# Hybrid trunk with mixture of experts: the delta rule's norm and transposes moved, branch C's gates a half unit later, the experts' tables, first gather and end rewritten

### Which function is being tuned?

```python
for l in range(DEPTH):                       # DEPTH = 2
    xn = rmsnorm(h, norm_mix[l])
    (aq, ak, av, bq, bk, bv, cx, cg, dq, dk, dv, dz, dbeta, da) = split_in_proj(xn @ w_in[l])
    o_a = diff_attention(...); o_b = moba_attention(...)
    o_c = rglru_mixer(...)                   # width-4 conv, two gates of 8 groups of 64, a scan, gelu
    o_d = gated_deltanet_mixer(...)          # below
    y_br = einsum('bsnw,nwd->bsnd', branches, w_branch[l])
    gates = sigmoid(einsum('bsd,dne->bsne', xn, w_gate[l]) + b_gate[l])
    h = h + sum(gates * y_br, axis=2) @ w_out[l]
    xn = rmsnorm(h, norm_ffn[l])
    h = h + (swiglu(xn, ...) if l % 2 == 0 else moe_swiglu(xn, ...))
return rmsnorm(h, norm_final)

def gated_deltanet_mixer(...):
    ...
    o = chunk_gated_delta_rule(q, k, v, g, beta)
    o = rmsnorm(o, norm_g) * silu(z)         # the norm that the change splits
    return o

def moe_swiglu(x, w_router, w1, w3, w2):
    top_v, top_i = top_k(x @ w_router, 2)
    top_p = softmax(top_v)
    gates = sum(one_hot(top_i, 8) * top_p[..., None], axis=-2)
    return sum(gates[..., e:e+1] * swiglu(x, w1[e], w3[e], w2[e]) for e in range(8))
```

### Which lines change?

- Delta rule: the five last VectorE operations of `d_o` become a step of their own in two parts (`d_norm`): part 0 one half unit later, part 1 ahead of the first attention item. The transposes of its output (`d_oT`) move from ahead of attention item 2 to behind item 11 and from banks 4 and 7 to banks 2 and 3; item 2 no longer waits for them.
- Branch C: `c_gates` and what follows move one half unit on.
- Experts' tables: `extra_pass`, called once in each of six chunks of pass 0, becomes one call of `extra_passes` for all six in chunk 7.
- First gather: done, multiplied by the gain and split in two halves (`gather_first`, `xsel_gain_first`, `xsel_hi_first`, `xsel_lo_first`), the counts in another bank; one more weight unit is split ahead of the first pass.
- End: the number of passes is loaded ahead of the loop over passes 3 to 7; what follows the passes stands as `final` in both branches of the test for extra passes. It leaves out the split of an extra pass's input; the last scatter goes by token tile first, and the squares of the final norm are taken in halves.

The diff, cut:

```diff
@@ -124,14 +125,15 @@
               ("inv_out", 0), wait, ("inv_in", 0), wait, wait]
     for r in range(LEVELS - BASE):
         chain += [("inv_p", r), ("inv_x", r)]
-    chain += [("d_v0", 0), ("d_s", 0), ("d_ks", 0), ("d_v1", 0), ("d_o", 0)]
+    chain += [("d_v0", 0), ("d_s", 0), ("d_ks", 0), ("d_v1", 0), ("d_o", 0), ("d_norm", 0)]
 
     attn = [[("attn", i)] for i in range(ATTN + 3)]
     last_a = ATTN // 2 - 1 + 3
...
-    attn.insert(2, [("d_oT", 0)])
+    attn[0].insert(0, ("d_norm", 1))
+    attn[11].append(("d_oT", 0))
     attn += [[("at_oT", 1)]]
 
     at_half = {}
@@ -142,8 +144,8 @@
 
     put(3, ("lambdas", 0))
     put(4, *[("c_conv", tap) for tap in range(TAPS)])
-    put(8, ("c_gates", 0), ("c_gelu_arg", 0), ("c_gelu_arg", 1), ("c_gated", 0))
-    put(11, ("c_gelu_tanh", 0), *[("c_decay", m) for m in range(NB)])
+    put(9, ("c_gates", 0), ("c_gelu_arg", 0), ("c_gelu_arg", 1), ("c_gated", 0))
+    put(12, ("c_gelu_tanh", 0), *[("c_decay", m) for m in range(NB)])
     for g in range(3):
         put(2 * (U_D + 2 + 2 * g), *[("d_conv", TAPS * g + tap) for tap in range(TAPS)])
     put(17, ("d_tanh", 0), ("d_silu", 0))
@@ -717,7 +719,8 @@
 
                 def d_oT(_):
                     pe.wait_ge(S["d_out_ready"], 1)
-                    to_features(dtmp, (4, 7), S["d_oT_psum"])
+                    pe.wait_ge(S["at_s_taken"], 8)
+                    to_features(dtmp, (2, 3), S["d_oT_psum"])
 
                 def attn(i):
...
@@ -736,7 +739,6 @@
                         pe.wait_ge(S["at_w_ready"], i - 1)
                         if i == 2:
                             pe.wait_ge(S["d_u_ready"], 4)
-                            pe.wait_ge(S["oD_ready"], TT)
                         else:
                             pe.wait_ge(S["at_t_ready"], i - 2)
...
@@ -1065,7 +1067,7 @@
                     from_psum(b, (2, 3), (S["at_oT_psum"], 2 * b))
 
                 def d_oT(_):
-                    from_psum(3, (4, 7), (S["d_oT_psum"], 0))
+                    from_psum(3, (2, 3), (S["d_oT_psum"], 0))
 
                 def stage(m):
...
@@ -1415,14 +1417,19 @@
                     o.step(dve.tensor_reduce(ss[:, 0:8], sq.rearrange("p t h d -> p (t h) d"), AX, ALU.add),
                            S["o_ss_ready"])
 
-                    dve.wait_ge(S["z_tanh"], 1)
+                def d_norm(part):
+
+                    v = TMPD.rearrange("p t h d -> p (t h) d")
                     z2 = zt[:, :, :].rearrange("p t d -> p (t d)")
-                    o.run(dve.scalar_tensor_tensor(z2, dusel.rearrange("p t h d -> p (t h d)"), 1.0,
-                                                   z2, ALU.add, ALU.mult))
-                    dve.wait_ge(S["o_rs_ready"], 1)
-                    o.step(dve.tensor_scalar(rtmp[:, 0:8], rstd[:, 0:8], 0.5, None, ALU.mult))
-                    v = TMPD.rearrange("p t h d -> p (t h) d")
-                    o.step(dve.tensor_tensor(v, v, bc_row(rtmp[:, 0:8], 8), ALU.mult))
+                    o.settle()
+                    if part == 0:
+                        dve.wait_ge(S["z_tanh"], 1)
+                        o.run(dve.scalar_tensor_tensor(z2, dusel.rearrange("p t h d -> p (t h d)"), 1.0,
+                                                       z2, ALU.add, ALU.mult))
+                        dve.wait_ge(S["o_rs_ready"], 1)
+                        o.step(dve.tensor_scalar(rtmp[:, 0:8], rstd[:, 0:8], 0.5, None, ALU.mult))
+                        o.run(dve.tensor_tensor(v, v, bc_row(rtmp[:, 0:8], 8), ALU.mult))
+                        return
                     o.step(dve.tensor_tensor(v, v, par_of("d_norm").unsqueeze(1).to_broadcast([P, 8, P]), ALU.mult))
                     o.step(dve.tensor_tensor(v, v, z2.rearrange("p (n d) -> p n d", n=8), ALU.mult),
...
@@ -1929,23 +1940,24 @@
                     e = p + 1
                     while e < EXPERTS and alike(p, e):
                         e += 1
+                    if e == EXPERTS:
+                        eng.wait_ge(S["table_ready"], 2)
+                        total = total_of()
                     if e - p > 1:
                         with eng.Fori(p, e) as r:
                             body(r)
                     else:
                         body(p)
                     p = e
-                eng.wait_ge(S["table_ready"], 2)
-                total = total_of()
-                with eng.If(total > EXPERTS):
+                with eng.If(total < EXPERTS + 1):
+                    final(total)
+                with eng.Else():
                     with eng.Fori(EXPERTS, PASSES) as r:
                         with eng.If(r < total):
                             body(r)
                         with eng.Else():
                             eng.nop()
-                with eng.Else():
-                    eng.nop()
-                return total
+                    final(total)
 
             def load_total(eng):
                 extra = eng.value_load(table_i[0:1, PASSES + 2:PASSES + 3], min_val=0, max_val=EXTRA)
...
@@ -2068,8 +2082,8 @@
                           ).then_inc(S["rank_psum"], 1)
 
                 def counts():
-                    pe.matmul(psum[7][:, 0:8], ones, m[:, 0, :], start=True, stop=False)
-                    pe.matmul(psum[7][:, 0:8], ones, m[:, 1, :], start=False, stop=True).then_inc(S["rank_psum"], 1)
+                    pe.matmul(psum[5][:, 0:8], ones, m[:, 0, :], start=True, stop=False)
+                    pe.matmul(psum[5][:, 0:8], ones, m[:, 1, :], start=False, stop=True).then_inc(S["rank_psum"], 1)
 
                 def gather(p, heavy):
 
@@ -2079,9 +2093,20 @@
                         at = k * s
                         for t in range(TT):
                             last = pe.matmul(psum[6 + at // 512][:, at % 512:at % 512 + s],
-                                             (h if first(p) else xs)[:, t, k * P:(k + 1) * P], sel[:, t, 0:s],
+                                             xs[:, t, k * P:(k + 1) * P], sel[:, t, 0:s],
                                              start=(t == 0), stop=(t == TT - 1))
                     last.then_inc(S["gather_psum"], 1)
+
+                def gather_first():
+
+                    pe.wait_ge(S["sel_ready"], 1)
+                    for f in range(2):
+                        for k in range(4):
+                            for t in range(TT):
+                                last = pe.matmul(psum[6 + f][:, k * LIGHT:(k + 1) * LIGHT],
+                                                 h[:, t, (4 * f + k) * P:(4 * f + k + 1) * P], sel[:, t, 0:LIGHT],
+                                                 start=(t == 0), stop=(t == TT - 1))
+                        last.then_inc(S["gather_psum"], 1)
 
                 def scatter(t, e):
 
...
@@ -2115,6 +2140,8 @@
                         elif b == 1:
                             pe.wait_ge(S["unit_lo"], splits_to(p, place))
                         for k in range(KD):
+                            if first(p) and c == 0 and i == 0 and j == 0 and k % 4 == 0:
+                                pe.wait_ge(S["xsel_lo_ready"], k // 4 + 1)
                             last = pe.matmul(out, x_st[a][:, k, :], w[b][:, k, :], start=(j == 0 and k == 0),
                                              stop=(j == len(products) - 1 and k == KD - 1))
                     last.then_inc(S[used[i]], 1)
...
@@ -2189,18 +2217,19 @@
                                 pe.wait_ge(S["xs_ready"], TT)
                             gather(p + 1, next_heavy(p))
 
-                total = passes(pe, body, lambda: load_total(pe))
-                pe.wait_ge(S["xsel_lo_ready"], total + 1)
-                turn(-1, total)
-                for c in (-2, -1):
-                    down(c, total, end=True)
-                pe.wait_ge(S["y_ready"], total * 2)
-                pe.wait_ge(S["selT_ready"], total)
-                for m in range(2):
-                    for t in range(TT):
-                        pe.matmul(last_bank(t, m), selgT[:, t * P:(t + 1) * P],
-                                  yexp[:, m * 512:(m + 1) * 512], start=True, stop=True
-                                  ).then_inc(S["scat_psum"], 1)
+                def final(total):
+                    turn(-1, total)
+                    for c in (-2, -1):
+                        down(c, total, end=True)
+                    pe.wait_ge(S["y_ready"], total * 2)
+                    pe.wait_ge(S["selT_ready"], total)
+                    for t in range(TT):
+                        for m in range(2):
+                            pe.matmul(last_bank(t, m), selgT[:, t * P:(t + 1) * P],
+                                      yexp[:, m * 512:(m + 1) * 512], start=True, stop=True
+                                      ).then_inc(S["scat_psum"], 1)
+
+                passes(pe, body, lambda: load_total(pe), final)
 
...
@@ -2297,14 +2328,19 @@
                         act.activation(yexp[:, m * 512:(m + 1) * 512], psum[4 + m][:, :],
```

(183 more changed lines are left out.)

45 lines of the change are left out of this document (25 added, 20 removed).

### Where does the old version spend its time?

The page is one execution under the profiler, slowest core; times in us unless marked ns, Lnnn a source line. Parts: engine busy times, 40 slices in busy tenths (PEclk is TensorE's granted clock), DMA queues, the critical chain, the costliest instruction groups (busy, mean ns, idle before and its releaser), DMA issues.

```text
span 1935.0 us, 34472 instructions
## 1 busy us (share of the span) xinstructions
PE 1826.0 (94%) x13336; PEld 1701.1 (88%) x13336; DVE 1531.6 (79%) x1912; ACT 1175.8 (61%) x1408; POOL 42.8 (2%) x35
## 2 busy tenths in 40 slices
PE   6999989989998999989998989999999999999997
PEld 6999979989998899978988789988888888988885
DVE  6886566855556787567769989899998989999996
ACT  4643356434434544445447666687887878887874
POOL 0010100000000000000000000000000000000000
PEclk9999989989999999989999999999999999999998
DMA  6436234454543444423567989899999999999994
GB/s 247 162 122 192 97 119 143 164 224 179 194 151 109 154 138 151 162 99 125 181 254 282 388 333 361 331 386 391 413 409 413 395 411 396 409 421 394 413 406 178
DMA packets 104902, 507.69 MB, mean 262 GB/s; under 512 B 16080, under 2 KB 32720, under 8 KB 57552
## 3 DMA queue, kind: packets, MB, share of 16 engines
q1 hardware_dynamic: 97392, 502.54, 67.3%
q10 hardware_dynamic: 7392, 3.54, 0.7%
HBM read 502.63 MB, written 3.41 MB: 262 GB/s over the span
## 4 chain that ended last, share of the span: by engine, by line
PE 32%; DVE 14%; issue 5%; ACT 1%; DVEq 0%; POOL 0%; POOLq 0%; ACTq 0%
PE banks_all L2118 16%; DVE wm_lo L2424 9%; PE banks_all L2163 6%; PE banks_all L2133 3%; PE banks_all L2148 2%; PE banks_all L2081 2%; PE banks_all L815 1%; PE banks_all L561 1%; PE banks_all L2093 1%; PE banks_all L796 1%; DVE w_lo L1165 1%; DVE acts L2436 1%; DVE work_c L1503 0%; DVE hm L2453 0%; DVE xm L2408 0%
## 5 line engine op out<-in xcount | busy, mean ns | idle before, releaser
L2424 DVE TENSOR_TENSOR wm_lo<-ring,wm_hi 128x2048 fp32r<-128x2048 f32 x322 | 729.9, 2286 | 4.8 <-ACT wm_hi L2225 4.5
L2225 ACT ACTIVATE wm_hi<-ring 128x2048 fp32r<-128x2048 f32 x322 | 604.7, 1910 | 11.3 <-DMA ring<-moe_units 8.9
L1165 DVE TENSOR_TENSOR w_lo<-raw,w_hi 128x1024 fp32r<-128x1024 f32 x208 | 257.1, 1244 | 140.3 <-ACT w_hi L853 139.7
L2118 PE MATMUL banks_all<-wm_hi,xm 128*128 128x256 f32 x2016 | 290.7, 290 | 21.7 <-DVE xm L2408 21.7
L2118 PEld LDWEIGHTS banks_all<-wm_hi,xm 128*128 128x128 f32 x2016 | 266.9, 194 | 42.8 <-ACT wm_hi L2225 16.4
L853 ACT ACTIVATE w_hi<-raw 128x1024 fp32r<-128x1024 f32 x208 | 217.6, 1052 | 108.0 <-PE banks_all L796 35.3
L2118 PE MATMUL banks_all<-wm_lo,xm 128*128 128x256 f32 x1792 | 257.9, 287 | 11.6 <-DVE wm_lo L2424 11.4
L2118 PEld LDWEIGHTS banks_all<-wm_lo,xm 128*128 128x128 f32 x1792 | 234.2, 194 | 17.0 <-DVE wm_lo L2424 16.3
L561 PE MATMUL banks_all<-x_hi,w_hi 128*128 128x256 f32 x1088 | 164.5, 295 | 0.9 <-ACT x_hi L423 0.9
L561 PE MATMUL banks_all<-x_lo,w_hi 128*128 128x256 f32 x1088 | 156.7, 288 | 0.4 <-DVE x_lo L431 0.4
L561 PE MATMUL banks_all<-x_hi,w_lo 128*128 128x256 f32 x1088 | 155.6, 287 | 0.0
(11 more groups left out here) (375 smaller groups left out, 2350.6 us busy)
## 6 DMA issues: line engine op xcount, KB each, us to landing
ring<-moe_units SPq DMA_DIRECT2D x336, 1024.0 KB, 7.8
raw<-mix_units SPq DMA_DIRECT2D x208, 512.0 KB, 3.8
work_c<-dense_units SPq DMA_DIRECT2D x16, 1024.0 KB, 4.8
raw<-dense_units SPq DMA_DIRECT2D x12, 1024.0 KB, 4.8
dcv<-dense_units SPq DMA_DIRECT2D x5, 1024.0 KB, 4.8
h<-x SPq DMA_DIRECT2D x2, 512.0 KB, 4.0
gates<-cdiag SPq DMA_DIRECT2D x2, 512.0 KB, 8.1
flat_u<-work_e ACTq DMA_DIRECT2D x2, 512.0 KB
```

Source lines behind the costliest of these rows:

```text
L1165: o.run(dve.tensor_tensor(w_lo[pair_of(u)][cut], raw[u % MIX_SLOTS][cut], w_hi[pair_of(u)][cut].bitcast(F32), ALU.subtract), S["unit_lo"])
L2118: last = pe.matmul(out, x_st[a][:, k, :], w[b][:, k, :], start=(j == 0 and k == 0), stop=(j == len(products) - 1 and k == KD - 1))
L2225: act.activation(pair_at(p, place)[0], slot_at(place), ACT.Copy).then_inc(S["unit_hi"], 1)
L2424: dve.tensor_tensor(b, slot_at(place), a.bitcast(F32), ALU.subtract).then_inc(S["unit_lo"], 1)
```

### What were the times without the change?

| | before |
|---|---|
| median of 3 runs | 1933.44 us (1932.86 to 1934.67) |
| the profiled execution, its own time | 1936.89 us |
| its span in the profile | 1935.0 us |
| TensorE busy | 1826.0 us, 94% |
| VectorE busy | 1531.6 us, 79% |
| ScalarE busy | 1175.8 us, 61% |
| mean granted TensorE clock | 0.975 |
| HBM read | 502.63 MB |

### What was predicted before the run?

TensorE was taken to bound the mixers and the heavy pass, VectorE pass 0 of the experts. Terms 16 + 6 + 6.5 + 1 + 5 = 34.5 us, taken as 32, gave 1901.5 us, range 1893 to 1912.

### Faster or slower?

Run time went down by 1.1%.

| | before | changed |
|---|---|---|
| median | 1934.06 us (1932.86 to 1937.87) | 1912.23 us (1910.36 to 1916.68) |
| runs | 4 | 4 |
| profiled execution, its own time | 1936.89 us | 1910.36 us |
| its span | 1935.0 us | 1908.2 us |
| mean granted TensorE clock | 0.975 | 0.982 |

The ratio of the changed kernel to the one before is 0.9892 (95% interval 0.9878 to 0.9907): 1.1% or 21.8 us faster by the medians, where 32 us were forecast. The two profiled executions lie 26.5 us apart in their times and 26.8 in their spans, more than the medians, since that of before took longer than its median and that of the changed kernel is the shortest of its four; the size is taken from the medians, and the traces are used for where the time lies.

A forecast was written before the change was run, and what follows sets the result against it.

The forecast's parts named there:

- the price of the delta part: Ahead of attention's first transpose in each layer: taking the delta output's copy out of the way saves 8 us, 16 in all.
- The clock: Behind TensorE's long wait ahead of attention: a granted clock of 0.60 costs some 3 us more, within the 8 us a layer.
- Branch C's gates: In each layer's mixers: half a unit ahead of the gates, 2.9 us of matmuls, saves 3 us with clock kept, 6 in all.
- The tables: In pass 0 of the experts, bound by VectorE: six calls of 10.2 us become 3.5 us batched, saving 6.5 us.
- The first gather: At the experts' first gather: doing it in halves gives 1 us.
- The end: After the last loop: loading the count ahead and falling into the last part saves 4 us, the earlier squares 1.
- The 2.5 us taken off for waits uncovered by others: On the whole sum: a removed wait often uncovers the next, so 34.5 us was lowered to 32.

### Why was the prediction right in its direction and wrong in its size?

**The main cause.** The kernel became 21.8 us faster because TensorE and VectorE lost four stretches on the path to the end. Undoing one part at a time gave, by the ratios to the kernel before and in brackets by the medians: branch C's gates a half unit later 6.4 us (7.7), the extra passes' tables in one call 4.8 us (5.5), the delta rule's part 2.7 us (4.9), the count loaded ahead of the loop and the last part without a join 1.9 us (3.2). These are 15.8 us by the ratios and 21.3 by the medians; only for the gates are the 95% intervals clear of each other, and for the other three the rows of the traces carry the price. The first gather in halves is too small for the times to show; by the rows it gave 0.9 us. The largest single part is the gates: by the traces the lead over the kernel before grows by 3.7 us in layer 0 and by 4.8 in layer 1.

**The step that failed: the price of the delta part.** The prediction took 8 us for each layer from TensorE's stall of 7.07 us ahead of attention's first transpose and the slow clock behind it, and said that attention's own softmax would leave 1 to 3 us of it. In the changed kernel 7.22 us are left, in both layers, and the half clock that sets in during them lasts 10.2 us as before. With the part put back alone the kernel took 1917.10 us against 1912.23, and in the attention of layer 0 TensorE's waits are 11.4 us in sum with the part put back and 9.6 with the new order, in layer 1 11.7 and 9.9: the term was forecast at 16 us and is worth 3 to 5.

Why: a wait was removed behind which another stood that is as long in the new order. TensorE runs through its list ahead of VectorE. VectorE works its own list in order, and between the delta rule's last matmuls and item 0's scores it had, in the changed order as in the old, the five operations of the norm (5.1 us), GpSimd's inverse root in the midst of them (VectorE idle for 1.53 us) and the splits of weights; item 0's scores begin at 237.22 us, when TensorE, since 237.0, has only the transpose of item 0's weights before it. These rows of the changed kernel's VectorE show the end of the norm and the beginning of item 0, and the last one the operation that TensorE waited for:

```profile
234.70 1.23 DVE L1433 TENSOR_TENSOR gates<-gates,par 128x1024 f32<-128x1024 f32 x1
235.97 1.23 DVE L1434 TENSOR_TENSOR gates<-gates,zt 128x1024 f32<-128x1024 f32 x1
237.22 0.42 DVE L1458 SCALAR_TENSOR_TENSOR sm<-banks_all,con 128x256 f32<-128x256 f32 x1
...
240.20 1.23 DVE L1167 TENSOR_TENSOR w_lo<-raw,w_hi 128x1024 fp32r<-128x1024 f32 x1 [1.89 <-ACT w_hi L855]
...
243.81 0.35 DVE L1473 SCALAR_TENSOR_TENSOR sm<-sm,small 128x128 f32<-128x128 f32 x1
```

The one order that tells the queue apart from everything else is the one with the norm moved, on VectorE alone, behind attention items 1 and 2: same operations, same half units. There the wait ahead of the first transpose is 0.42 us and the kernel takes 1904.34 us, 9.3 us less than the changed one by the ratios. So the stall is set by what stands ahead of item 0 on VectorE, and the trace before could have said so. These rows of it show TensorE's last matmuls ahead of the stall and the last operation of item 0's softmax:

```profile
244.25 1.12 PE L561 MATMUL banks_all<-x_hi,w_lo 128*128 128x256 f32 x8
...
249.21 0.35 DVE L1466 SCALAR_TENSOR_TENSOR sm<-sm,small 128x128 f32<-128x128 f32 x1
```

The softmax ends at 249.56 us, 4.2 us after TensorE had stopped at 245.37. The copy cost only the last 2.9 of the 7.07 us. Counted from the end of the delta rule's last output matmuls, the first transpose comes 22.1 us later before the change and 20.1 with it: 0.9 of the 2.9 us went again, as the softmax ended 20.1 us behind those matmuls in place of 19.2. That the stall is no shorter for it is because TensorE, too, has less to do ahead of it: it no longer waits 1.2 us for VectorE on the way, and it makes the delta output's transposes later.

**The clock.** The prediction gave the clock behind the long wait 3 us a layer. That mechanism holds. In layer 0 the order with the norm behind items 1 and 2 still has 7.3 us of waits, in pieces of at most 2.1, where the changed kernel has 9.6 with one of 7.2; the granted clock is 1.00 there against 0.50 (the 1.2 GHz level of the two) from 239.0 to 249.2 us, and 4.1 us are gained by the traces, 1.8 more than the waits fell. The Trainium skill, "TensorE: Matmul & The Clock Gate", section "HAM oscillation — how this bites in real kernels", warns of long idle gaps that put the clock down; by that rule one long wait costs more than the same time in short ones, and the traces of layer 0 agree. In layer 1 they agree in part: the clock fell behind a wait of 2.1 us too, for 3.4 us where it was 10.2 with the long one. The price of one wait is uneven, too: with the same wait of 7.2 us, and the same code up to it, the half clock lasts 10.2 us in the trace of the changed kernel and 6.8 in that of the kernel with the count loaded behind the loop.

**Branch C's gates: right, and undersized.** The forecast was 3 us a layer for 2.9 us of matmuls moved ahead of the wait. The waits fell from 3.57 and 4.05 to 1.40 and 0.99 us, 5.2 us in sum, and the 16 matmuls behind them from 5.27 and 5.41 to 3.72 us, 3.2 us in sum, since the clock no longer falls: 8.4 us by the rows against 6 forecast, which had left out that the gates' own matmuls run faster. Put back alone it cost 6.4 us by the ratios and 7.7 by the medians.

**The tables: right, and somewhat oversized.** 6.5 us were forecast, from 10.2 us for six calls and 3.5 for one. The one call takes 3.2 us. In the chunks behind it VectorE now waits 2.0 us for ScalarE, which it did not before, so that the lead grows by 4.8 us from the tables to the end of pass 0; put back alone the part cost 4.8 us by the ratios and 5.0 by the traces. The heavy pass, bound by TensorE, keeps it to the end, as the prediction said.

**The first gather: borne out by the rows, too small for the times.** 1 us was forecast from overlap. With the gather in one piece the kernel took 1913.80 us, the same within an interval of 5 us to either side. In two traces in which the gather's matmuls take the same time, 6.02 us in halves and 6.00 in one piece, VectorE's next weight split comes 7.4 us behind the gather's first matmul with the halves and 8.3 without, 0.9 us. The trace of the changed kernel shows 5.1 us there, 3.0 less than before; some 2 of them are 3.79 us of matmuls at full clock in that one execution, against 6.0 to 7.1 at a lower one in all others, and that is chance.

**The end: somewhat oversized, with the wrong engine named.** 5 us were forecast, 4 for the stall behind the loop and 1 for the squares. By the traces 3.4 us come between the last chunk and the copy of the output banks, and 1.3 between that copy and the last multiplication (9.94 against 8.67 us), of which 0.9 went again in the last transfer out. The prediction had TensorE wait for VectorE. With the load and the join alone put back, TensorE itself stands 2.96 us with no releaser and continues at half clock, and the kernel loses 3.3 us by the traces and 1.9 by the ratios. What the halved squares and the new order of the last scatter bring was not tried apart.

**The sum.** The terms 16, 6, 6.5, 1 and 5 would have to be about 3 to 5, 6 to 8, 5, 1 and 2 to 4, which makes 17 to 23. The 2.5 us taken off for waits uncovered by others was far too little for the one term where such a wait stood in the trace.

### What carries over to other kernels?

Before a wait is priced, read what the waiting engine needs next and when that is ready: here the next operand came 4.2 us into a stall of 7.07, so the wait that ended last was worth 2.9 us. Where every engine follows one list in order, look for the cause of a stall in the queue of the engine that is behind, and move what nobody needs yet from ahead of the operation that it holds up. Parts of one or two microseconds read from a pair of traces are checked against a second execution, in which the clock is the same in that stretch, before they are booked.

### What did the runs show of the hardware that was not expected?

The clock differs between executions in stretches that no wait explains away: the first gather's 32 matmuls took 3.79 us in one trace and 6.00 to 7.09 in seven others, after the same 1.3 us wait, with kernels that are nearly the same up to there. Some 2 us of a lead read from one pair of traces was that. Around 100 us it is the same, with no wait of TensorE over 0.2 us: the changed kernel's trace keeps the clock, and the seven others have 6.8 us at half clock, which begin during 32 small matmuls of 128x8. The window in the changed kernel, then in the one with the count loaded behind the loop, whose code is the same up to there:

```profile
100.20:107.20 7.00, 7.00 (x61) 7.00 (x61) 5.13 (x24) 3.40 (x6) 0.00 (x0) 1.00 0.24 78
```

```profile
100.50:107.30 6.80, 6.80 (x33) 6.80 (x33) 3.85 (x22) 1.37 (x3) 0.00 (x0) 0.50 0.26 81
```

GpSimd's scaling of 8 columns in the delta norm takes 1.23 us in the traces, exactly as long as VectorE's operation that runs beside it, where a scaling of one column with VectorE idle takes 0.19. By the Trainium skill, "SBUF — State Buffer", section "Who interferes with whom", a VectorE instruction with two inputs from SBUF contends with a GpSimd instruction that reads SBUF, for a pair of ports that is locked by one of them. These rows of the changed kernel agree; the inverse root behind the scaling ends 0.03 us before VectorE's next operation, which waits for it:

```profile
228.07 1.23 POOL L388 TENSOR_SCALAR small<-small 128x8 f32<-128x8 f32 x1 [37.89 <-DVE small L1417]
229.48 2.52 POOL L389 TENSOR_TENSOR small<-small,con 128x8 f32<-128x8 f32 x1 [0.17 <-POOL small L388]
```

```profile
228.02 1.23 DVE L1167 TENSOR_TENSOR w_lo<-raw,w_hi 128x1024 fp32r<-128x1024 f32 x1
229.28 1.22 DVE L1427 SCALAR_TENSOR_TENSOR zt<-gates,zt 128x1024 f32<-128x1024 f32 x1
232.03 0.17 DVE L1430 TENSOR_SCALAR small<-small 128x8 f32<-128x8 f32 x1 [1.53 <-POOL small L389]
```

In the kernel before VectorE has nothing beside the inverse root, and there it takes 1.64 us in place of 2.52:

```profile
235.71 1.64 POOL L387 TENSOR_TENSOR small<-small,con 128x8 f32<-128x8 f32 x1 [0.17 <-POOL small L386]
```

From these two rows some 0.9 of the 1.53 us that VectorE waits would be the two engines in each other's way, and the rest the inverse root itself; that is an estimate, as no run separated the two and the length of a GpSimd row is rough.
